# Routing with logits between transposes and positions from prefix sums, with moved work in the compression and state-space stages

## The edit

- Routing, both layers: the logits of tile i-1 are issued after the transposes of tile i. DVE forms running sums `earlier` of `mem` over the tiles; the counts are one product and the positions two products of 512 columns.
- Compressed branch: the position tables are added on POOL inside the stick-breaking stage, one of 16 pieces after every third of its 48 steps, and the first key weights are loaded there. In the tile loop one DVE operation forms p out of e, and the sum over the heads is two POOL additions.
- State-space scan and output: each scan step also transposes its 128 channels and does its share of the first four of 16 gate units (8 products of 512 columns each), with `rate`, `st`, `ps_e` in one buffer where there were two and `ps_y` in two banks where there were four. The output stage does the other 12 units and then all of the output product.
- The handover tile `acc` is split in two halves, the lower of which holds gate weights during the scan.

```diff
+class CompressHead:
+
+
+    def __init__(self, nc, ctx):
+        m = Stage(nc, ctx, "ch")
+        self.kpos = ctx.enter_context(nc.sbuf_tensor("ch_kpos", [P, 2, 2, 16, NCMP], F32, side="right"))
+        self.w1k = ctx.enter_context(nc.sbuf_tensor("ch_w1k", [P, 16, 256], F32, side="right"))
+        self.pos = ctx.enter_context(nc.sbuf_tensor("ch_pos", [P, 2, 16], F32, side="right"))
+        self.pos_in, self.w1k_in, self.kpos_done = m.sem("pos_in"), m.sem("w1k_in"), m.sem("kpos_done")
+
+    def add_pos(self, eng, keep, kind, part):
+        odd, g, late = part // 4, part // 2 % 2, part % 2
+        h = slice(odd * HD, (odd + 1) * HD)
+        src = keep["kcT"] if kind == 0 else keep["vcT"]
+        v = src[h, g, :].rearrange("p (n r) -> p r n", r=16)[:, odd::2, :]
+        return eng.tensor_tensor(self.kpos[h, kind, g, 8 * late:8 * late + 8, :], v[:, :, late:late + NCMP],
+                                 self.pos[h, kind, 8 * late:8 * late + 8].unsqueeze(2).to_broadcast([HD, 8, NCMP]), ALU.add)
...
+            for i, pp in enumerate((pos_k, pos_v)):
+                with nc.allow_non_contiguous_dma(reason="2048 elements"):
+                    sp.dma_start(head.pos[:, i, :], pp.rearrange("(i two) d -> (two d) i", two=2)).then_inc(head.pos_in, 16)
+            sp.dma_start(head.w1k[:, :, :], k_w1.rearrange("(i p) f -> p i f", p=P)).then_inc(head.w1k_in, 16)
...
+                if n % 3 == 2:
+                    k = n // 3
+                    if k == 0:
+                        pool.wait_ge(head.pos_in, 32)
+                    pool.wait_ge(later_done, n + 1)
+                    head.add_pos(pool, keep, k // 8, k % 8).then_inc(head.kpos_done, 1)
+                    pool.wait_ge(head.kpos_done, k + 1)
...
-            pool.wait_ge(pos_in, 32)
-            add_pos(pool, 1, kpos_v)
+            pool.memset(psum4[:, :, :, :], 0.0).then_inc(zeroed, 1)
+            pool.wait_ge(zeroed, 1)
+            for i in range(NT):
+                p = p_[:, i % 2, :, :].rearrange("p (g r) n -> p g r n", g=2)
+                pool.wait_ge(p_done, i + 1)
+                if i:
+                    pool.wait_ge(heads_added, i)
+                pool.tensor_tensor(pairs[:, :, :, :], p[:, :, 0:2, :], p[:, :, 2:4, :], ALU.add).then_inc(paired, 1)
+                pool.wait_ge(paired, i + 1)
+                pool.tensor_tensor(psum4[:, i % 2, :, 1:NCMP + 1], pairs[:, :, 0, :], pairs[:, :, 1, :], ALU.add).then_inc(heads_added, 1)
...
-                pe.wait_ge(w1_in[kind], 16)
-                pe.wait_ge(kpos_k if kind == 0 else kpos_v, 1)
+                if kind:
+                    pe.wait_ge(w1v_in, 16)
+                else:
+                    pe.wait_ge(head.w1k_in, 16)
+                    pe.wait_ge(head.kpos_done, 16)
...
-                then(dve.tensor_tensor(e, e, wide(st[:, 2, :]), ALU.mult))
                 if i >= 2:
                     dve.wait_ge(t_done, i - 1)
-                dve.tensor_tensor(p, e, mcmp[:, i, 1, :].unsqueeze(1).to_broadcast([P, 8, NCMP]), ALU.mult).then_inc(p_done, 1)
+                dve.scalar_tensor_tensor(out=p, in0=e, scalar=mcmp[:, i, 1, 0:1], in1=wide(st[:, 2, :]), op0=ALU.mult, op1=ALU.mult).then_inc(p_done, 1)
                 if i + 1 < NT:
                     shift(i + 1)
-                dve.wait_ge(p_done, i + 1)
-                then(dve.tensor_reduce(psum4[:, :, 1:NCMP + 1], p.rearrange("p (g r) n -> p g n r", g=2), AX, ALU.add))
-
-                base = psum4[:, :, :]
+                if i:
+                    gated(i - 1)
+                dve.wait_ge(heads_added, i + 1)
+
+                base = psum4[:, i % 2, :, :]
...
+            def logits(i):
+                pe.wait_ge(t_act, i + 1)
+                pe.wait_ge(t_dve, i + 1)
                 for c in range(KC):
                     x = pe.matmul(ps_r[:, i, :], hT[:, c, i * P:(i + 1) * P], w_r[:, c, :], start=(c == 0), stop=(c == KC - 1),
                                   skip_group_check=True)
-            x.then_inc(logits_done, 1)
+                return x
+
+            for i in range(NT):
+                for n in (2 * i, 2 * i + 1):
+                    c0 = 4 * (n % 2)
+                    if n >= 2:
+                        pe.wait_ge((t_act, t_dve)[n % 2], n // 2)
+                    for c in range(4):
+                        x = pe.transpose(ps_t[:, n % 2, c * P:(c + 1) * P],
+                                         M.tile(i)[:, c0 + c::KC], M.ident[:, :])
+                    x.then_inc(transposed, 1)
+                if i == 1:
+                    pe.wait_ge(rw_in, 16)
+                if i:
+                    logits(i - 1)
+            logits(NT - 1).then_inc(logits_done, 1)
...
-            for j in range(NT):
-                x = pe.matmul(ps_r[:, 0, :], before[:, 1, :], mem[:, j, :], start=(j == 0), stop=(j == NT - 1), skip_group_check=True)
+            x = pe.matmul(ps_r[:, 0, :], before[:, 1, :], earlier[:, NT, :], start=True, stop=True, skip_group_check=True)
             x.then_inc(cnt_done, 1)
 
-            for i in range(NT):
-                for j in range(i + 1):
-                    x = pe.matmul(ps_p[:, i, :], before[:, 0 if j == i else 1, :], mem[:, j, :], start=(j == 0), stop=(j == i),
-                                  skip_group_check=True)
+            pe.matmul(ps_p[:, :, :].rearrange("p i e -> p (i e)"), before[:, 0, :], mem[:, :, :].rearrange("p i e -> p (i e)"), start=True, stop=False)
+            x = pe.matmul(ps_p[:, :, :].rearrange("p i e -> p (i e)"), before[:, 1, :], earlier[:, 0:NT, :].rearrange("p i e -> p (i e)"), start=False, stop=True)
...
-            dve.tensor_reduce(mem[:, :, :], onehot.rearrange("p i k e -> p i e k"), AX, ALU.add).then_inc(members, 1)
+            then(dve.tensor_reduce(mem[:, :, :], onehot.rearrange("p i k e -> p i e k"), AX, ALU.add))
+            then(dve.memset(earlier[:, 0, :], 0.0))
+            for i in range(NT - 1):
+                then(dve.tensor_tensor(earlier[:, i + 1, :], earlier[:, i, :], mem[:, i, :], ALU.add))
+            dve.tensor_tensor(earlier[:, NT, :], earlier[:, NT - 1, :], mem[:, NT - 1, :], ALU.add).then_inc(members, 1)
...
+class GluHead:
+
+
...
+        self.first = hand.low[:, :, :].rearrange("p i d -> p (i d)").rearrange("p (c n) -> p c n", c=KC)
+        self.ps_z = m.ps("ps_z", [P, 4, 512])
+        self.first_in, self.z_mm = m.sem("first_in"), m.sem("z_mm")
...
+                if s == INS:
+                    sp.dma_start(glu.first[:, :, :], w_glu.rearrange("(c p) n -> p c n", p=P)[:, :, 0:512]).then_inc(glu.first_in, 16)
...
             def ends(s):
-                if s >= 2:
-                    pe.wait_ge(e_read, s - 1)
+                if s:
+                    pe.wait_ge(e_read, s)
...
                 x.then_inc(e_mm, 1)
 
             def within(s):
                 pe.wait_ge(ins_in[s % INS], 16 * (s // INS + 1))
-                if s >= 2:
-                    pe.wait_ge(y_done, 2 * (s - 1))
+                if s:
+                    pe.wait_ge(yt_done, 2 * s)
...
             def before(s):
...
-                x.then_inc(y_mm, 2)
+                x.then_inc(y_mm, 1)
+
+            def turned(s):
+                pe.wait_ge(y_done, 2 * (s + 1))
+                for j in range(L):
+                    x = pe.transpose(ps_y[:, j // 4, (j % 4) * P:(j % 4 + 1) * P], y[:, j, :], ident[:, :])
+                x.then_inc(yt_mm, 1)
+
+            def gates(s, f0):
+                pe.wait_ge(yt_done, 2 * s + 1)
+                if s == 0:
+                    pe.wait_ge(glu.first_in, 16)
+                for f in range(f0, f0 + 2):
+                    x = pe.matmul(glu.ps_z[:, f, :], glu.first[:, s, f * P:(f + 1) * P], yT[:, s, 0:512], start=(s == 0), stop=(s == NS - 1))
+                    if s == NS - 1:
+                        x.then_inc(glu.z_mm, 1)
 
             ends(0)
-            ends(1)
             for s in range(NS):
                 within(s)
+                if s + 1 < NS:
+                    ends(s + 1)
                 before(s)
-                if s + 2 < NS:
-                    ends(s + 2)
+                if s:
+                    gates(s - 1, 0)
+                turned(s)
+                if s:
+                    gates(s - 1, 2)
+            gates(NS - 1, 0)
+            gates(NS - 1, 2)
...
             rates(0)
-            rates(1)
             for s in range(NS):
+                if s + 1 < NS:
+                    rates(s + 1)
+                act.wait_ge(y_mm, s + 1)
+                if s:
+                    act.wait_ge(yt_mm, s)
                 for two in range(2):
-                    act.wait_ge(y_mm, 2 * s + two + 1)
-                    out = y.rearrange("p j (q g) -> p q j g", g=2 * GC)[:, QS * s:QS * s + QS, :, two * GC:(two + 1) * GC]
-                    act.activation(out, ps_y[:, (2 * s + two) % 4, :].rearrange("p (q j h) -> p q j h", q=QS, j=L), ACT.Gelu_apprx_tanh).then_inc(y_done, 1)
-                if s + 2 < NS:
-                    rates(s + 2)
```

(65 more changed lines are left out.)

200 lines of the change are left out of this document (69 added, 131 removed).

## The program it belongs to

```python
def reference(x, ...):
    h = x
    for layer in range(2):
        mixed = hybrid_attention_mixer(h, ...) if layer % 2 == 0 else s5_mixer(h, ...)
        h = layer_norm(DN_ALPHA * h + mixed, ...)
        h = layer_norm(DN_ALPHA * h + moe_ffn(h, ...), ...)
    return h

# hybrid_attention_mixer, the compressed branch
    kc_blk = (kc_tok[:, :, cmp_idx] + cmp_pos_k).reshape(B, G, n_cmp, CMP_LEN * d)
    vc_blk = (vc_tok[:, :, cmp_idx] + cmp_pos_v).reshape(B, G, n_cmp, CMP_LEN * d)
    k_cmp = jax.nn.gelu(kc_blk @ cmp_k_w1) @ cmp_k_w2
    v_cmp = jax.nn.gelu(vc_blk @ cmp_v_w1) @ cmp_v_w2
    p_c = masked_softmax(s_c, cmp_end[None, :] <= t[:, None])
    imp = jnp.einsum('bgrqn,nm->bgqm', p_c, overlap)      # then the top 8 blocks by imp

# s5_mixer: u = x @ w_in, a complex diagonal scan over the sequence (64 groups of 64 states)
    y = jax.nn.gelu(y).astype(x.dtype)
    y = y * jax.nn.sigmoid(y @ w_glu)
    return y @ w_out

# moe_ffn: 64 experts in 8 groups, the best 4 groups, the best 6 experts of a token
    scores = jax.nn.sigmoid((xf @ router).astype(jnp.float32))
    ...
    order = jnp.argsort(flat_e)             # tokens of an expert in blocks
    counts = jnp.bincount(flat_e, length=N_EXPERTS)
    dest = pad_start[se] + jnp.arange(n_assign) - start[se]
    ...
    shared = (jax.nn.silu(xf @ sh_gate) * (xf @ sh_up)) @ sh_down
```

## Where the time went without the edit

| what | before |
| --- | --- |
| time, median of 3 runs | 3572.17 us (3566.75 to 3580.99) |
| time of the profiled execution | 3567.09 us |
| its span | 3565.3 us |
| PE busy | 3267.0 us (92%) |
| DVE, ACT, POOL busy | 1184.3, 669.7, 657.9 us |
| PE busy from 600 to 700 us (compressed branch), granted clock | 70.34 us of 100, 0.59 |
| PE busy from 1050 to 1200 us (first routing), granted clock by 50 us | 138.19 us of 150; 0.79, 0.87, 0.99 |
| PE busy from 2200 to 2300 us (scan), DVE busy, granted clock | 57.01 and 83.26 us of 100, 0.80 |
| PE busy from 2800 to 3400 us (experts), DMA share | 598.89 us of 600, 0.98 |

### One profiled run, no edit

The page is one execution under the profiler, slowest core; times in us unless marked ns, Lnnn a source line. Parts: engine busy times, 40 slices in busy tenths (PEclk is TensorE's granted clock), DMA queues, the critical chain, the costliest instruction groups (busy, mean ns, idle before and its releaser), DMA issues. The chain is left out here.

```text
span 3565.3 us, 34088 instructions
## 1 busy us (share of the span) xinstructions
PE 3267.0 (92%) x11305; PEld 1711.2 (48%) x11305; DVE 1184.3 (33%) x2527; ACT 669.7 (19%) x1238; POOL 657.9 (18%) x867
## 2 busy tenths in 40 slices
PE   8999987799999999999999598589899999999976
PEld 4445443754447544444444245544464444444432
DVE  0013334765444422222121374912363221222114
ACT  1012443176401111111111022110010111111100
POOL 0011324011100022222222016600001222222210
PEclk9999998599998999999999799799999999999988
DMA  3011302000212399999997533031116999999964
GB/s 120 24 44 64 134 1 57 4 1 1 84 65 87 130 340 343 348 346 338 348 345 262 190 84 65 30 119 48 71 46 236 345 344 343 351 339 333 344 209 154
DMA packets 165791, 636.06 MB, mean 178 GB/s; under 512 B 44916, under 2 KB 60084, under 8 KB 115380
## 3 DMA queue, kind: packets, MB, share of 16 engines
q1 hardware_dynamic: 126996, 529.47, 39.7%
q0 software_dynamic: 38688, 105.19, 11.2%
HBM read 564.32 MB, written 105.91 MB: 188 GB/s over the span
## 5 line engine op out<-in xcount | busy, mean ns | idle before, releaser
L1649 PE MATMUL m1e_ps_gu<-m_w,m1e_xT 128*128 128x512 f32 x1024 | 462.6, 595 | 1.2 <-DMA m_w<-in_l_w_up 0.9
L1649 PE MATMUL m0e_ps_gu<-m_w,m0e_xT 128*128 128x512 f32 x1024 | 462.5, 595 | 1.0 <-DMA m_w<-in_l_w_up 0.8
L1649 PEld LDWEIGHTS m1e_ps_gu<-m_w,m1e_xT 128*128 128x128 f32 x1024 | 185.8, 191 | 187.8 <-issue 186.7
L1649 PEld LDWEIGHTS m0e_ps_gu<-m_w,m0e_xT 128*128 128x128 f32 x1024 | 185.8, 191 | 187.8 <-issue 185.7
L1248 POOL DMA_INDIRECT m_work<-h,m_idx x128 | 133.4, 1042 | 663.7 <-DVE m_idx L1245 631.5
L1672 PE MATMUL m0e_ps_y<-m_w,m0e_aT 128*128 128x512 f32 x512 | 230.2, 592 | 1.0 <-DVE m0e_aT L1749 1.0
L1672 PE MATMUL m1e_ps_y<-m_w,m1e_aT 128*128 128x512 f32 x512 | 230.2, 592 | 1.0 <-DVE m1e_aT L1749 1.0
L298 PE MATMUL proj_ps_mm<-proj_w,proj_xT 128*128 128x512 f32 (+1 forms) x512 | 198.8, 544 | 0.0
L1672 PEld LDWEIGHTS m1e_ps_y<-m_w,m1e_aT 128*128 128x128 f32 x512 | 97.2, 190 | 123.1 <-issue 123.1
L1672 PEld LDWEIGHTS m0e_ps_y<-m_w,m0e_aT 128*128 128x128 f32 x512 | 97.2, 190 | 123.1 <-issue 123.1
L298 PEld LDWEIGHTS proj_ps_mm<-proj_w,proj_xT 128*128 128x128 f32 x512 | 95.6, 190 | 90.3 <-issue 85.1
(11 more groups left out here) (526 smaller groups left out, 4760.6 us busy)
## 6 DMA issues: line engine op xcount, KB each, us to landing
m_w<-in_l_w_gate SPq DMA_DIRECT2D x129, 1024.0 KB, 8.3
m_w<-in_l_w_up SPq DMA_DIRECT2D x129, 1024.0 KB, 17.8
m_w<-in_l_w_down SPq DMA_DIRECT2D x129, 1024.0 KB, 22.2
sums<-sb_zeros SPq DMA_DIRECT2D x32, 512.0 KB, 5.7
m_w<-sums SPq DMA_DIRECT2D x32, 512.0 KB, 11.9
proj_w<-in_l_w_in SPq DMA_DIRECT2D x5, 2048.0 KB, 8.1
h<-m0h_acc SPq DMA_DIRECT2D x16, 512.0 KB, 2.7
ao_xr<-in_x SPq DMA_DIRECT2D x8, 512.0 KB, 4.0
```

The lines of the kernel that those rows point to most:

```text
L1649: x = pe.matmul(ps_gu[:, s % 2, :], xT[:, s % 2, c, :], M.gu(s, c), start=(c == 0), stop=(c == KC - 1))
```

## A guess before measuring

The prediction took TensorE, busy for 92% of the span, as the bound, with each changed stage passing its delay on whole. Gains of 28 + 24 + 30 = 82 us took 3572 to 3490 us, range 3468 to 3520.

## Measured

| kernel | median of the runs, us | lowest to highest |
| --- | --- | --- |
| before | 3571.81 (4 runs) | 3566.75 to 3580.99 |
| changed | 3464.46 (4 runs) | 3460.42 to 3467.61 |

The profiled execution of the changed kernel took 3467.61 us.

The account below looks back on a forecast made before the run.

Parts of the forecast that it names:

- 12 us fall of the clock in the first routing: First routing's logits: 26.48 us against the second's 14.48 us, taken as a matter of the clock; half of 12 us counted.
- 28 for the state-space stages: Scan and output stage: about 41 us of transposes and four gate units leave the output stage; net gain 28 us after charges.
- 24 for the compressed branch: Compressed branch: 20 us of TensorE's first wait and 7 us of the tile loop go, less 3 us; net 24 us.
- 30 for the routings: Both routings: 8 us a layer from positions and counts, 4 us a layer from hidden evictions, half of 12 us of clock.
- The charge on the scan: State-space scan: moved work costs 4 us over the steps and 9 us for the last step's tail.
- The positions: Routing: positions' 8.20 us and counts' 1.9 us become about 2 us of wide products, 8 us a layer; DVE's chain follows.
- The 16 additions moved to POOL: Stick-breaking stage: the additions on POOL cost it about 3 us.
- The strongest way to end slower: Scan: single buffers make a serial chain, doubling eight steps of about 12 us; 96 us lost, 3586 us; slower 0.02.

## Afterwards

### Why the prediction was 25.5 us too high

The time fell by 107 us, from 3571.81 to 3464.46 us, 99.5 us of it between the two traces. What left TensorE's path there: in the state-space scan and its output stage 36.7 us, 30.4 us of them gate products and pauses and 6.3 us transposes and their evictions; in the compressed branch 17.9 us of a wait of 21.8 us, and about 1 us a tile; 7.8 us of small products in each routing; and, by the new order of transposes and logits, 4.6 us in each routing and 12.6 us more of half clock in the first. The largest single part is the state-space one: with its two stages put back alone the kernel took 3505.91 us, 41 us more, 35.8 of them in those stages.

What failed in the forecast is the size of three terms of its sum. It charged 13 us for moving work into the scan, and 7.6 us were paid. It put two pauses of the output stage at nothing, and 2.8 us of them went. It counted half of a 12 us fall of the clock in the first routing, and all of it went. By the traces the sum should have been 99.5 and not 82 us: 8.7 us more in the state-space stages, 7.9 us more in the routings, 1 us less in the compressed branch and 1.9 us more elsewhere. The other 8 us lie between the traced executions and the medians.

- **The direction was right, and the gain came from the three parts that were named.** The forecast was 82 us out of 28 for the state-space stages, 24 for the compressed branch and 30 for the routings. The traces show 36.7, 23.0 (25.5 less 2.5 in the stages ahead of it) and 37.9 us, and 1.9 us elsewhere.

- **The charge on the scan was mis-sized.** The forecast charged 4 us over the eight steps of the scan, into which transposes and gate products moved, and 9 us for the tail, the time from the last state product to the output stage's first product. The steps cost nothing: the last state product started 107.58 us after the first product of the scan, before the change 107.61 us. The tail cost 7.6 us (12.73 against 5.17 us). The new products filled waits for DVE, and the granted clock in the scan rose from 0.76 to 0.88, so the state products of most steps took 2.06 us where they had mostly taken 3.3 to 3.8. With the gate products moved out again the clock was 0.77, DVE waited 3.9 us for TensorE in three steps, and the scan was 2.5 us longer. The Trainium skill, in "TensorE: Matmul & The Clock Gate", section "HAM oscillation — how this bites in real kernels", says of a product loop with long waits for its operands that it pays the change of the clock anew in every turn. The scans agree as far as they go: with waits of 3.7 to 5.7 us in most steps the granted clock was 0.76, with waits of 0.5 to 2.8 us it was 0.88.

- **Two pauses were left out.** The output stage had waited 1.41 us for DVE twice, between the gate product and the output product. All gate units now come before the output product and both pauses are gone, 2.8 us that the forecast had put at nothing.

- **The clock in the first routing was counted by half, and it came whole.** The first routing's logits had taken 26.48 us and the second's 14.48. The forecast took the 12 us between them as a matter of the clock and gave the change 6 of them. A second trace of the kernel before showed 26.48 us again, and with the new order alone put into that kernel the logits ran at full clock from the third tile on, the first routing took 15.3 us less, and the kernel 3548.90 us beside 3567.73. So the fall belongs to that kernel, and the new order ends it there. With the first of the shared expert's products after the logits, which ran partly at half clock as well, the first routing's order was worth 17.2 us and not the 10 forecast. The old order put back into the changed kernel cost only 3.5 us a layer, though, with both rows at 14.40 us. That run lacked the pause of 0.83 us which TensorE makes before the logits of the kernel before, and the new order removes that pause too; whether the pause, the order or something else in the changed kernel decides stays open.

- **The positions went as forecast.** From 9.8 to 1.94 us in both layers, 7.8 us each for a forecast of 8. DVE's longer way to the sums ended under the hidden products, with 1.5 us to spare in the first routing, and TensorE did not wait for DVE's next chain, the one that works out the slots. That chain did not follow in full, though: in the first routing, timed from the start of the counts, it began 4.8 us earlier, not 7.8, and it now ends 0.8 us before TensorE needs it, where it had 3.8 us to spare. Alone in the kernel before the new positions gave 19 us (12 to 27).

- **The compressed branch went as forecast.** TensorE had waited 21.8 us for the position tables. The barrier between the stages kept 1.7 us of that and a new wait for the value weights, which was not in the sum, took 2.2 us, so 17.9 us went, and 0.97 us a tile, for a forecast of 20 and 0.9. The 16 additions moved to POOL into the stick-breaking stage had been charged with 3 us. They took 1.27 us each, TensorE's waits for DVE in that stage stayed at 21.7 us, and the stage grew by 0.9 us, which the additions need not have caused: with the old stage back in the changed kernel it was as long.

- **The last 8 us are the runs' own spread.** The profiled executions differ by 99.5 us and the medians by 107. The profiled execution of the kernel before was 4.7 us under its median and that of the changed kernel 3.2 us over. The kernel before is the wider one: its 13 runs in one batch went from 3552.5 to 3583.4 us, the changed kernel's four from 3460.4 to 3467.6. The time of a run goes with its granted clock: in that batch 0.952 in the run of 3552.5 us and 0.943 in the run of 3583.4 us. Half clock in the second routing, seen in one of two traces of the kernel before and worth 11.5 us on its logits row, would be a part of such a spread; the runs were not traced one by one.

- **The strongest way to end slower did not happen.** With one buffer where there were two, the forecast saw a chance that the scan becomes a serial chain of DVE, TensorE and ACT, 96 us longer. It kept its 107.6 us. DVE had to wait in that chain only in the run without the gate products, at a lower clock, and there for 3.9 us.

### What to carry to other kernels

Where DVE sets the pace of a loop and TensorE waits in it, products of a later stage can be free there, and the loop's own products may run at a higher clock with them: look at the granted clock of that loop before pricing them. Where rows of the same line take 26 us in one layer and 14 us in another, take a second trace before calling it chance. Independent products issued between transposes cover the evictions: 4.6 us in each routing here, and in one kernel the end of a fall of the clock that followed TensorE's short pauses.

### What the hardware showed

- TensorE stayed at half clock while it was busy without a break: 1090 to 1111 us in the first trace of the kernel before, 21 us busy of 21, granted 0.50, in products of 64 columns; it rose within the wider hidden products that followed. The same products ran at 1.00 in the second routing. The Trainium skill, in "TensorE: Matmul & The Clock Gate", section "What's actually happening", says that the moment of a change depends on where the first product falls in a count that does not start with the kernel, and so varies from run to run. The traces show such shifts: the clock rose again within the hidden products at 1113 us in the first trace of the kernel before and at 1116 us in that of the kernel with the new positions alone. Whether the second routing falls at all in a run (14.48 us once, 26.02 us once) no run here explains; the first fell in each of the three traces that have its old stage and all that comes before it (26.48, 26.48 and 26.63 us).
- The compressed branch of the changed kernel ran at a granted clock of 0.56 over 66.60 us in which TensorE was busy for 59.14 us. In the loop itself TensorE was busy without a break for 28.81 us (640.39 to 669.20 us) at 0.50, and a tile took 7.20 us. Eight 128x128 transposes took 1.09 us at full clock and 1.97 us at half in the scan without the gate products. (Transposes have one record each in these rows, other than the products, which have two.)
- Work added on one engine let another finish earlier. Up to the last state product DVE, which sets the scan's pace, had 98.16 us of work in 110.03 us without the gate products and waited 3.9 us for TensorE; with them it had 99.55 us of work in 107.58 us and did not wait for TensorE.
